# Attention scores straight from the split Q and K tiles: three products on 32 or 64 rows instead of a stacked operand built through DRAM

## What was changed

There are two sets of QH, QL, KH, KL, one for even and one for odd pairs. A score reads the head's own rows of them: 32 rows for each of the two maps of an A head, 64 rows for a C head. Each 512 keys take three matmuls that add up in PSUM. `store_pair`, `load_stack`, their DRAM tensors and semaphores go. What waited for stores now waits for the last score that reads the set. The second set and `v_a` take the place of the stack tiles, `v_a` is loaded as soon as the projection is over, and the two masks are loaded during stage 1.

```diff
@@ memory
-        stack = [[at(f"stack{s}{i}", [P, S], F32R) for i in range(4)] for s in range(2)]
+        QH, QL = [None, at("QH1", [P, S], F32R)], [None, at("QL1", [P, S], F32R)]
+        KH, KL = [None, at("KH1", [P, S], F32R)], [None, at("KL1", [P, S], F32R)]
+        v_a = at("v_a", [P, NQ, W_BR])
...
+        def pair_scored(p):
+            u = UNITS.index((2 * p + 1, NQ - 1))
+            return ITEM_NO["s", u, 1 if p < 2 else 0] + 1
@@ SP, stage 1
-                if step - 10 in SPLIT_AT and SPLIT_AT.index(step - 10) % 2:
-                    store_pair(0, SPLIT_AT.index(step - 10) // 2)
+                if step == (NT - 2) * KT + 2:
+                    sp.wait_ge(wl_done, NT - 2)
+                    sp.dma_start(mask_a[:], a["c_mask_a"]).then_inc(mask_in, 16)
+                if step == (NT - 1) * KT + 2:
+                    sp.wait_ge(wl_done, NT - 1)
+                    sp.dma_start(mask_c[:], a["c_mask_c"]).then_inc(late_in, 16)
@@ SP, stage 2
-            load_stack(0, 0, FIRST, first_stack)
-            sp.dma_start(mask_a[:], a["c_mask_a"]).then_inc(mask_in, 16)
-            load_stack(0, FIRST, S)
+            for j in range(2):
+                sp.wait_ge(nat_out_done[j], 16 * 4)
+            sp.dma_start(v_a[:], nat_out["va"]).then_inc(va_in, 16)
             gates_stored(sp)
-            sp.dma_start(v_a[:], nat_out["va"]).then_inc(va_in, 16)
-            load_stack(1)
-            sp.dma_start(mask_c[:], a["c_mask_c"]).then_inc(late_in, 16)
             for u in range(NU + 1):
                 h, q = UNITS[u] if u < NU else (8, 0)
-                if q == NQ - 1 and h in (0, 2, 4):
-                    store_pair(h // 2 + 1, 0)
-                    store_pair(h // 2 + 1, 1)
-                if q == 1 and h >= 1 and h + 1 < 8:
-                    load_stack(h + 1)
@@ POOL, split_pair
-                if p >= 1 and i == 0:
-                    pool.wait_ge(qk_out, stored(p - 1))
+                if p == 1 and i == 0:
+                    pool.wait_ge(proj, ALL_CHUNKS)
+                if p >= 2 and i == 0:
+                    pool.wait_ge(scored, pair_scored(p - 2))
@@ ACT, split_wo
-                    act.wait_ge(qk_out, stored(3))
+                if k >= 6:
+                    act.wait_ge(scored, pair_scored(2))
@@ PE, scores
-                sl = stack[h % 2]
-                if u == 0:
-                    pe.wait_ge(first_stack, 16 * 4)
-                if u == FIRST // P or (q == 0 and h >= 1):
-                    pe.wait_ge(stack_in[h % 2], stacked(h))
+                qh, ql, kh, kl = (t[h // 2 % 2] for t in (QH, QL, KH, KL))
+                cq = slice(q * P, (q + 1) * P)
+                if q == 0:
+                    pe.wait_ge(split_done, 4 * (h // 2 + 1))
...
+                    r0 = DKA * (2 * (h % 2) + c) if h < HA else DHC * (h % 2)
+                    r = slice(r0, r0 + (DKA if h < HA else DHC))
                     for k0 in range(0, w, 512):
-                        k1 = min(w, k0 + 512)
-                        if h < HA:
-                            ins = pe.matmul(out[:, k0:k1], sl[2 * c][:, q * P:(q + 1) * P], sl[2 * c + 1][:, k0:k1],
-                                            start=True, stop=True)
-                        else:
-                            pe.matmul(out[:, k0:k1], sl[0][:, q * P:(q + 1) * P], sl[1][:, k0:k1], start=True, stop=False)
-                            ins = pe.matmul(out[:, k0:k1], sl[0][:, q * P:(q + 1) * P], sl[2][:, k0:k1],
-                                            start=False, stop=True)
+                        ck_ = slice(k0, min(w, k0 + 512))
+                        pe.matmul(out[:, ck_], qh[r, cq], kh[r, ck_], start=True, stop=False)
+                        pe.matmul(out[:, ck_], qh[r, cq], kl[r, ck_], start=False, stop=False)
+                        ins = pe.matmul(out[:, ck_], ql[r, cq], kh[r, ck_], start=False, stop=True)
```

More of the change, by code:

```diff
@@ L183, in build @@
         v_base = top[0]
-        v_a = at("v_a", [P, NQ, W_BR])
+        top[0] += 2 * 4 * S
         wo = [at("wo0", [P, 2, D], F32R)]
@@ L214, in build @@
         top[0] = k_base
-        KH, KL = at("KH", [P, S], F32R), at("KL", [P, S], F32R)
+        KH[0], KL[0] = at("KH0", [P, S], F32R), at("KL0", [P, S], F32R)
         top[0] = v_base
@@ L233, in build @@
         top[0] = nat_base
-        QH, QL = at("QH", [P, S], F32R), at("QL", [P, S], F32R)
+        QH[0], QL[0] = at("QH0", [P, S], F32R), at("QL0", [P, S], F32R)
         assert top[0] <= p_end
@@ L302, in build @@
         sn_d = dram("sn_d", [2, NB, HCA])
-        qa_d, ka_d = dram("qa_d", [2, 4, 2, DKA, S]), dram("ka_d", [2, 4, 4, DKA, S])
-        qc_d, kc_d = dram("qc_d", [2, 2, 2, DHC, S]), dram("kc_d", [2, 2, P, S])
         x_d, xs_d = a["x_prompt"][0], a["x_sample"].rearrange("b t d -> (b t) d")
@@ L341, in build @@
         misc_out = sem("misc_out")
-        qk_out = sem("qk_out")
-        first_stack = sem("first_stack")
-        stack_in = [sem(f"stack_in{i}") for i in range(2)]
         va_in, vc_nat_in = sem("va_in"), sem("vc_nat_in")
@@ L552, in _ @@
             sp.dma_start(cs[:, 0:2, :], a["state_conv"][0][:, 1:3, :]).then_inc(misc_out, 16)
[L554 to L561, removed]
-                    else:
-                        for i in ((2 * g, 2 * g + 1) if e else (g,)):
-                            dst = (ka_d if e else qa_d)[p, :, i]
-                            sp.dma_start(dst, src[:].bitcast(F32)).then_inc(qk_out, 16)
             turn_no = [0]
@@ L636, in _ @@
             sp.wait_ge(proj, ALL_CHUNKS)
[L638 to L660, removed]
             def load_wo(k):
@@ L805, in split_pair @@
                     pool.wait_ge(job, JOB_NO["cpv", NB - 1, 0] + 1)
-                if p >= 1 and i == 0:
-                    pool.wait_ge(qk_out, stored(p - 1))
+                if p == 1 and i == 0:
+                    pool.wait_ge(proj, ALL_CHUNKS)
+                if p >= 2 and i == 0:
+                    pool.wait_ge(scored, pair_scored(p - 2))
                 src = tile_of[(("qa0", "qa1", "qc0", "qc1"), ("ka0", "ka1", "kc0", "kc1"))[i // 2][p]][:, 0:S]
                 high, low = ((QH, QL), (KH, KL))[i // 2]
+                high, low = high[p % 2], low[p % 2]
                 if i % 2 == 0:
```

1 line of the change is left out of this document (removed).

## What the kernel has to compute

```python
qa, ka, va, ga, xb, gb, qc, kc, vc, gc = project(hp, ln_pre[l], w_in[l])   # rms_norm(x) @ w_in
# branch A, 4 heads, c = 0, 1, 32 dimensions each
sc = einsum("bqhcd,bkhcd->bhcqk", q, k) * 32 ** -0.5      # causal
p  = softmax(sc);  out = (p[:, :, 0] - lam * p[:, :, 1]) @ v
# branch C, 4 heads of 64 dimensions; three windows merged by their denominators
sc = einsum("nbqhd,nbkhd->nbhqk", q, k) * 64 ** -0.5
y  = x + rms_norm(concat(a * silu(ga), b * silu(gb), c * silu(gc)) @ w_out, ln_post)
```

## The kernel as it stood

| | us |
|---|---|
| median of 3 runs | 931.1 (926.66 to 931.57) |
| the profiled execution | 933.41 |
| its span, first to last instruction | 931.5 |
| PE busy | 709.3 (76%) |
| DVE busy | 522.5 (56%) |
| ACT busy | 334.9 (36%) |
| POOL busy | 285.7 (31%) |
| mean granted TensorE clock | 0.879 of full speed |
| moved between memory and core | 148.44 MB |

### Profiler output for the unedited kernel

The page is one execution under the profiler, slowest core; times in us unless marked ns, Lnnn a source line. Parts: engine busy times, 40 slices in busy tenths (PEclk is TensorE's granted clock), DMA queues, the critical chain, the costliest instruction groups (busy, mean ns, idle before and its releaser), DMA issues.

```text
span 931.5 us, 11456 instructions
## 1 busy us (share of the span) xinstructions
PE 709.3 (76%) x4192; PEld 573.2 (62%) x4192; DVE 522.5 (56%) x845; ACT 334.9 (36%) x729; POOL 285.7 (31%) x195
## 2 busy tenths in 40 slices
PE   4799899999599886896137841877556259979996
PEld 4699898888488765785024521454444256668885
DVE  5646664665385674635237650696834478655222
ACT  6522322313022311211016721676637366652111
POOL 4034455465164553353004201421131262000000
PEclk9999999999799999798558775889878579979999
DMA  7443668966877877656445424332314261812231
GB/s 241 168 150 105 197 199 270 311 205 191 274 259 250 293 218 229 208 177 250 141 142 169 151 93 148 111 102 67 108 53 151 83 187 41 69 1 94 95 107 70
DMA packets 87277, 148.44 MB, mean 159 GB/s; under 512 B 14131, under 2 KB 57955, under 8 KB 87222
## 3 DMA queue, kind: packets, MB, share of 16 engines
q1 hardware_dynamic: 68790, 80.60, 29.0%
q0 software_dynamic: 18432, 67.12, 21.8%
HBM read 124.47 MB, written 23.26 MB: 159 GB/s over the span
## 4 chain that ended last, share of the span: by engine, by line
PE 46%; DMA 28%; DVE 9%; SPq 5%; POOL 4%; issue 4%; ACT 3%; another core or an unknown queue 0%; DVEq 0%; ACTq 0%; POOLq 0%
PE ps L1809 7%; DMA ka_d<-KL 7%; PE ps L1810 6%; PE ps L1811 6%; DMA kc<-in_w_out 4%; DMA TMP<-gate_d 4%; PE ps L1873 4%; PE ps L1945 3%; PE ps L1946 3%; PE ps L1947 3%; DMA kbuf<-in_cache_a_k,index 3%; DMA stack<-kc_d 3%; PE ps L1784 2%; DMA stack<-ka_d 2%; DMA kc_d<-KL 2%
## 5 line engine op out<-in xcount | busy, mean ns | idle before, releaser
L1809 PE MATMUL ps<-xh,wh 128*128 128x344 f32 x576 | 199.5, 346 | 1.5 <-DVE xl L1220 1.5
L1810 PE MATMUL ps<-xl,wh 128*128 128x344 f32 x576 | 189.4, 329 | 0.0
L1811 PE MATMUL ps<-xh,wl 128*128 128x344 f32 x576 | 189.0, 328 | 0.0
L1277 DVE TENSOR_TENSOR prod<-kbuf,qrep 128x1024 f32<-128x1024 f32 x64 | 86.9, 1357 | 99.9 <-DMA kbuf<-in_cache_a_k,index 99.4
L1809 PEld LDWEIGHTS ps<-xh,wh 128*128 128x128 f32 x576 | 112.8, 196 | 23.5 <-issue 23.1
L766 POOL DMA_INDIRECT kbuf<-in_cache_a_k,index x64 | 73.8, 1153 | 133.3 <-DVE sc L1279 127.0
L1810 PEld LDWEIGHTS ps<-xl,wh 128*128 128x128 f32 x576 | 113.2, 196 | 0.0
L1811 PEld LDWEIGHTS ps<-xh,wl 128*128 128x128 f32 x576 | 112.9, 196 | 0.0
L1837 PE MATMUL ps<-stack,stack 128*128 128x512 f32 (+3 forms) x96 | 36.8, 476 | 88.2 <-DMA stack<-ka_d 64.3
L774 POOL DMA_INDIRECT vbuf<-in_cache_a_v,index x64 | 67.7, 1058 | 117.4 <-PE ps L1784 105.0
L1418 DVE CUSTOM_DVE_ANT_0 T<-ps,mask_a 128x128 f32<-128x128 f32 (+7 forms) x64 | 46.1, 754 | 85.2 <-ACT E L1040 50.0
(11 more groups left out here) (262 smaller groups left out, 1183.8 us busy)
## 6 DMA issues: line engine op xcount, KB each, us to landing
wraw<-in_w_in SPq DMA_DIRECT2D x24, 512.0 KB, 8.4
gate_d<-passing SPq DMA_DIRECT2D x8, 516.0 KB, 4.7
TMP<-gate_d SPq DMA_DIRECT2D x8, 516.0 KB, 6.0
xraw<-in_x_prompt SPq DMA_DIRECT2D x8, 512.0 KB, 5.0
out<-nat SPq DMA_DIRECT2D x8, 512.0 KB, 5.4
stack<-kc_d SPq DMA_DIRECT2D x8, 512.0 KB
kc<-in_w_out SPq DMA_DIRECT2D x8, 512.0 KB, 11.9
x_res<-in_x_prompt SPq DMA_DIRECT2D x8, 512.0 KB, 4.2
```

The source lines that it names most:

```text
L1277: link(dve.tensor_tensor(prod[:], kbuf[n % 2][:], qrep[b % 2][:].unsqueeze(1).to_broadcast([P, CH, W_BR]), ALU.mult))
L1809: pe.matmul(pr, wh[t % 2][:, k, :], xh[:, k, cols], start=(k == 0), stop=False)
L1810: pe.matmul(pr, wh[t % 2][:, k, :], xl[:, k, cols], start=False, stop=False)
L1811: ins = pe.matmul(pr, wl[t % 2][:, k, :], xh[:, k, cols], start=False, stop=(k == KT - 1))
```

## Measured

New time over old: 0.911, so faster.

The changed kernel takes 846.9 us (median of 4 runs, 844.6 to 848.26) where the kernel before, run beside it, takes 929.9 (926.66 to 931.57): a ratio of 0.911 [0.907, 0.915]. Forecast were 854 us, with a range of 826 to 895.

A forecast was written before the change was run, and what follows sets the result against it. Stage 2 was taken to be held by 0.5 MB transfers in one in-order list, mostly the stack tiles' round trip. 933.4 - 103.6 (waits) + 26.4 (added products) = 856.2, less 2.3 for the median: 854 us, range 826 to 895.

The forecast's parts named there:

- The round trip holds stage 2: Stage 2: 0.5 MB transfers in one in-order list, mostly stack tiles' stores and reloads, stop all engines; forecast chance 0.56.
- Which wait is worth what: PE's waits: four stack waits gain 60 us, `v_c` 12, `w_out` 21, each counted as a term of its own.
- Stage 2 without the waits: 297 us: Stage 2 with the removed waits gone, before added work: some 297 us long, PE busy for 240, 81%.
- The added products: 26.4 us: Stage 2 scores: 240 more matmuls, 41 us of work at best, 76 at worst, lengthen it by 26 us.
- the ceiling as a rate: Stage 2: PE can reach the 87% busy of one dense stretch, so (240 + 41)/0.87 = 323 us.
- Stage 1: 4 us: Stage 1: six stores go, two masks come; half of PE's 8.4 us of gather waits gained, 4 (0 to 8).
- The bounds of the gain, 82 to 113: All removed waits together: 103.6 us gained, between 82 and 113.
- Hidden (828): Rival, stage 2: PE's idle time takes in the added matmuls and the clock rises; 828 us, chance 0.16.
- The low clock stays (894): Rival, stage 2: extra columns run at 0.42 us per 512, 40 us more than 323; 894 us, chance 0.12.
- The next transfer (894): Rival: `v_a`, `v_c`, gate tiles or V gathers stop PE instead, about 40 us come back; 894 us, chance 0.09.
- Unhidden weight loads (948): Rival, stage 2: all 432 score matmuls pay 0.19 us more for weight loads, 94 us above 323; 948 us, chance 0.05.

## Review

### Why the prediction was right, and where its steps were not

- **The round trip holds stage 2, and taking it away gives far more than the products cost.** Right. The change itself shows it, 89 us less with 240 matmuls more, and the stores that come back in stage 1 (16 us) and the copies in place of the loads (0.999) say that the traffic did it.
- **Which wait is worth what.** The sum gave 60 us to the stack waits and 33 to `v_c` and `w_out`, as if each went by itself. They share one cause: with the stack waits gone and copies for traffic, `v_a`, a gate tile and `v_c` take 67.5 us from PE (30.2 + 20.2 + 17.1), though copies delay them more than the loads did. The prediction asked what was late next only for the case that the traffic goes too; then nothing is: no wait for `v_a` (3 forecast) and none for `v_c` (4).
- **Stage 2 without the waits: 297 us.** Mis-sized. To the first matmul of the output projection the forecast is 293.0 (392.6 - 99.6), and the kernel without the added products has 310.7: the waits gone gave 82 us there, not 99.6. In their place stand waits in the loop of PE, DVE and ACT, among them the 7.5 us behind the last pair's splits.
- **The added products: 26.4 us.** Mis-sized; 8.7 in the trace. The step that failed is the ceiling as a rate: 281 us of work divided by 0.87. PE was at 80% without the products, 88% with them and 92% with as many again, so a share seen in one dense stretch is no limit to divide by. How much idle time is left counts: the first 32 us of busy time cost 9, the next 55 cost 46. The two errors, 17.7 us each, cancel, so that stage 2 came out at 73.2 us less by luck and its length is no proof of the working.
- **Stage 1: 4 us.** Mis-sized; 16. I took half of PE's waits for V gathers. The K gathers that DVE waits for were held too (99.4 us before, 83.7 after). These 12 us are all of the forecast's error in the profiled executions: -88.8 against -77.2.
- **The bounds of the gain, 82 to 113.** The terms' own bounds add up to 78 and 117; nothing hung on it.
- **Hidden (828).** Three quarters true for the products' price (24 of 32 us of busy time were taken in), not for the time, as the base was longer.
- **The low clock stays (894).** Half right: the clock rose only from 0.77 to 0.82 in stage 2, because narrow products let it fall. It costs 4.4 us of stage 2, not 40. That PE's idle time takes in slow matmuls as it takes in more of them is the likely reason, and not shown.
- **The next transfer (894).** It did not come: no wait of PE for a DMA is left in stage 2. With the copies in, it is just what happens.
- **Unhidden weight loads (948).** Excluded: loads of 0.18 us lie under matmuls that start 0.23 apart on 32 and 64 rows, as one of 0.19 did on 128. The Trainium skill's rule that the row group must differ ("TensorE: Matmul & The Clock Gate", Part 3, "The mechanism"), cited in the prediction, is not borne out here, neither for full nor for narrow rows. Of a drain at a change of tiling mode PE's list of waits shows nothing either.

Open: that the two-engine pattern is what made 0.5 MB so dear (argued, not tried); how the 82 us that stage 2 gave divide between the waits for the stacks and the delay of what stood behind them, as the copies' large packets delay more than the loads did; whether another issuing queue would have helped the kernel before; and the products' cost in the time, 7 to 19 us where the stage says 8.7, as the times of the kernel without them spread over 15.

### What to carry to other kernels

A DMA that heads the list of waits can be one of several that are late together: bring the traffic back without the wait before pricing the wait, and compare the packets' sizes, as a stand-in of the same bytes can be another traffic. Read the DMA share of a stretch in which all engines stand still; the 0.12 to 0.13 here, near 2/16, suggests that two DMA engines are full and the others idle, and then the first dimension of the transfers' patterns is to be looked at before their bytes or their queue. Added work on an engine that idles in a loop costs little until the idle time is used up, and then most of it; doubling it once more shows on which side one is. Compare stages, not only times, where one stage scatters and the edit is in another.

### What the runs showed of the hardware that was not expected

- PE's granted clock was 0.50 over 20 us in which PE was busy for 20.00, with 28 of its 82 matmuls scores on 32 rows, and 0.91 in the same stretch of the kernel whose scores are on all rows, with PE busy for 16.14.
- Six stores of 0.5 MB beside the gathers of stage 1 cost 16 us, though its DMA share from 300 us on is no higher with them (0.70) than without (0.73).
- Packets of copies from memory to memory held 58 KB on the average and took 2.1 us each, and one 1 KB packet of another queue passed for each of them (36 and 36 in 30 us). Loads of the same tiles into the core came in packets of 4 KB and 0.16 us.
- The 1 MB of `v_a` landed after 6.1, 16.3, 26.4 and 56.4 us in four kernels, with a mean DMA share in stage 2 that was never above 0.38.
- A DVE step on 128x32 elements took 0.18 us, or 2.24 beside POOL's subtraction on 128x1024. The Trainium skill, "SBUF — State Buffer", "SBUF: two separate sides", has the two engines share a pair of ports as a lock; that the long step ends with POOL's (600.02 and 599.96) agrees with it.
